# Twenty-one extra turns of a block of x on TensorE at the start of a two-layer decoder trunk

### What does this kernel compute?

```python
c_act = jax.nn.silu(c)
for i in range(DEPTH):                       # DEPTH = 2
    mod = (c_act @ ada_w[i] + ada_b[i])[:, None, :]
    sh1, sc1, g1, sh2, sc2, g2 = jnp.split(mod, 6, axis=-1)
    h = rms_norm(x, norm_mix_g[i]) * (1 + sc1) + sh1
    y = gla_mixer(h, ...) if i % 2 == 0 else moba_mixer(h, ...)
    x = x + g1 * y
    h = rms_norm(x, norm_mlp_g[i]) * (1 + sc2) + sh2
    x = x + g2 * sq_relu_mlp(h, mlp_w1[i], mlp_w2[i])
```

### What does the change do?

Three calls of a new helper stand in `first_norm` of TensorE: 3 turns after the first four products into columns, 4 after the second half of the second rows, and 14 at the end, ahead of the input projection. Each turns the same 128x128 block of x by the identity into PSUM bank 6, where nothing reads it.

```diff
+            def idle_products(n):
+
+                for _ in range(n):
+                    tr(ps[:, 6, 0:P], x[:, 0, 0:P], eye[:, :])
+
             def first_norm():
...
                 ada_rows(2, 0, 7)
                 pe.wait_ge(pos_cp, 1)
                 ada_cols(0, 4)
+                idle_products(3)
                 ada_rows(2, 1, 7)
+                idle_products(4)
                 pe.wait_ge(vec_ok, 1)
                 ada_cols(1, 5)
+                idle_products(14)
```

### What does the profiler show before the change?

One profiled execution on the slowest core, in us unless ns is written; L12 is line 12 of the kernel. 1 busy time (PEld: TensorE's weight loads), 2 busy tenths in 40 slices (PEclk: granted clock), 3 DMA queues, 4 the chain that ended last, 5 costly groups with the idle time before them and its releaser, 6 DMA issues.

```text
span 636.6 us, 9047 instructions
## 1 busy us (share of the span) xinstructions
PE 611.4 (96%) x3371; PEld 516.1 (81%) x3371; DVE 469.7 (74%) x654; ACT 341.7 (54%) x582; POOL 39.4 (6%) x65
## 2 busy tenths in 40 slices
PE   4699899899999999999999999999999999999997
PEld 2377788677888998998977788788789899899985
DVE  3747896988868978989887988766687555455455
ACT  4446536378545445435459687666954543544440
POOL 3030020100001100101100000000000000000000
PEclk9799899999999999999999999999999999999999
DMA  8999589885788998999964664345376555556501
GB/s 287 387 359 393 192 290 381 304 310 183 241 293 321 378 357 314 366 365 330 353 249 155 211 192 170 134 133 196 127 262 208 192 181 177 181 192 198 198 1 66
DMA packets 59084, 156.43 MB, mean 246 GB/s; under 512 B 2818, under 2 KB 3312, under 8 KB 59056
## 3 DMA queue, kind: packets, MB, share of 16 engines
q1 hardware_dynamic: 47296, 112.41, 50.0%
q0 software_dynamic: 11760, 43.67, 19.2%
HBM read 155.02 MB, written 1.05 MB: 245 GB/s over the span
## 4 chain that ended last, share of the span: by engine, by line
PE 78%; DVE 8%; issue 2%; ACT 2%; DVEq 0%; ACTq 0%
PE ps L507 13%; PE ps L508 13%; PE ps L509 13%; PE ps L704 7%; PE ps L703 7%; PE ps L702 7%; PE ps L514 4%; PE ps L516 3%; PE ps L515 3%; DVE w_lo L1435 1%; DVE spare L1435 1%; PE ps L626 1%; PE ps L635 1%; DVE arena L1600 1%; DVE x L1603 1%
## 5 line engine op out<-in xcount | busy, mean ns | idle before, releaser
L1049 ACT ACTIVATE w_hi<-w_raw 128x1024 fp32r<-128x1024 f32 x180 | 189.0, 1058 | 209.4 <-PE ps L509 105.5
L1435 DVE TENSOR_TENSOR w_lo<-w_raw,w_hi 128x1024 fp32r<-128x1024 f32 x180 | 218.0, 1221 | 97.2 <-ACT w_hi L1049 97.0
L704 PE MATMUL ps<-a_hi,w_lo 128*128 128x256 f32 x384 | 108.7, 283 | 0.0
L703 PE MATMUL ps<-a_lo,w_hi 128*128 128x256 f32 x384 | 108.7, 283 | 0.0
L702 PE MATMUL ps<-a_hi,w_hi 128*128 128x256 f32 x384 | 108.6, 283 | 0.0
L507 PE MATMUL ps<-w_hi,m_hi 128*128 128x512 f32 x256 | 100.3, 392 | 0.0
L508 PE MATMUL ps<-w_lo,m_hi 128*128 128x512 f32 x256 | 99.8, 390 | 0.0
L509 PE MATMUL ps<-w_hi,m_lo 128*128 128x512 f32 x256 | 99.7, 389 | 0.0
L507 PE MATMUL ps<-w_hi,a_hi 128*128 128x512 f32 x224 | 93.7, 418 | 6.0 <-DVE a_lo L1589 5.4
L508 PE MATMUL ps<-w_lo,a_hi 128*128 128x512 f32 x224 | 89.1, 398 | 0.0
L509 PE MATMUL ps<-w_hi,a_lo 128*128 128x512 f32 x224 | 89.0, 397 | 0.0
(11 more groups left out here) (203 smaller groups left out, 696.7 us busy)
## 6 DMA issues: line engine op xcount, KB each, us to landing
w_raw<-in_mlp_w_dram SPq DMA_DIRECT2D x64, 1024.0 KB, 5.5
ada_raw<-in_ada_w_dram POOLq DMA_DIRECT2D x40, 1024.0 KB, 6.8
w_raw<-in_gla_w_in_dram SPq DMA_DIRECT2D x12, 1024.0 KB, 15.5
w_raw<-in_moba_w_in_dram SPq DMA_DIRECT2D x12, 1024.0 KB, 7.2
ada_raw<-in_ada_w_dram SPq DMA_DIRECT2D x4, 1024.0 KB, 12.3
arena<-in_ada_w_dram SPq DMA_DIRECT2D x4, 1024.0 KB, 14.1
w_raw<-in_gla_w_out_dram SPq DMA_DIRECT2D x4, 1024.0 KB, 10.6
w_raw<-in_moba_w_out_dram SPq DMA_DIRECT2D x4, 1024.0 KB, 4.8
```

Source lines behind the costliest of these rows:

```text
L703: mm(o, w_hi[:, u, w], a_lo[:, a, :], start=False, stop=False)
L704: z = mm(o, w_lo[:, u, w], a_hi[:, a, :], start=False, stop=u == 3 and k == 1)
L1049: A(dst, w_raw[:, c // 2, c % 2], ACT.Copy).then_inc(hi_made, 1)
L1435: V.tensor_tensor(out, w_raw[:, c // 2, c % 2], w.bitcast(F32), ALU.subtract).then_inc(lo_made, 1)
```

### How long did it take before?

| | |
|---|---|
| time, median of 3 runs | 636.44 us (636.2 to 636.76) |
| the profiled execution: own time, span | 638.38 us, 636.6 us |
| TensorE (PE) busy | 611.4 us, 96% of the span |
| VectorE (DVE) busy | 469.7 us, 74% |
| ScalarE (ACT) busy | 341.7 us, 54% |
| mean granted TensorE clock | 0.992 of full speed |
| DMA | 156.43 MB, mean 246 GB/s |

### What was expected?

The prediction took full DMA engines, and the weights landing at 51.85 us, to bound the kernel's early part. 2.5 us gained and about 2.4 us waited out left 636.44 - 0.1 = 636.3 us, range 634.3 to 637.4 us.

### What happened to the run time?

The kernel needs nearly the same time, 0.28% more.

The changed kernel is slower: 639.00 us as the median of 20 runs (636.87 to 640.95), against 637.03 us of the kernel before in 20 runs (635.84 to 639.23). The ratio is 1.0028, with a 95% interval of 1.0019 to 1.0037, so about 1.8 us. Each kernel's own executions spread over 3 to 4 us; that spread is part of the story. The profiled execution took 640.26 us, with a span of 638.5 us.

What follows compares the result with a forecast made beforehand.

Steps and rivals of the forecast that it cites:

- 3, 4 and 14 of them take about 0.7, 0.9 and 3.2 us: In three TensorE waits at the start, products at 0.23 us each would fit to within 0.1 us each.
- The first unit's products at 2.4 GHz and a lead of 2.5 us at 30 us: The 12 products from 25.17 to 30.43 us would take half of 5.26 us, putting TensorE some 2.5 us ahead.
- That landing keeps its time: ScalarE's next weights at 51.85 us would land unchanged, since full DMA engines set it, whatever TensorE does.
- 2.5 us gained, about 2.4 us waited out again, and 0.1 us lost or won: TensorE's lead from the start would be lost waiting for the weights at 51.85 us, leaving 0.1 us.
- The way to slower: New TensorE waits for modulation rows at 28 to 37 us, clock falling there, gate 1.5 us late: 638.0 us; slower 0.11.

### Why was the prediction wrong?

It said 636.3 us, no change that counts, in a range of 634.3 to 637.4 us; measured were 639.00 us against 637.03 us. Of the 2.7 us between forecast and measurement 0.6 us are the kernel before itself, which the forecast took at 636.44 us.

The main cause, as far as the runs show it, is TensorE's clock behind two later waits, at 71 and at 121 us, where VectorE sets the time and TensorE idles. Behind such a wait the clock can go to 1.2 GHz, and each such fall costs 1.3 to 1.6 us in a stretch that TensorE bounds. In the one pair of traces before and after, the fall behind 71 us is in both; the fall behind 121 us is in the changed kernel alone and makes 1.57 us of the 1.9 us. In all six traces that have it, it costs 1.57 to 1.60 us. With turns of the identity in just these two waits the clock stayed at 1.00 there in the traces, and the kernels with and without the products came to 638.39 and 638.00 us: 0.39 us apart instead of 1.6 to 2.0 us. That filling had costs of its own, some 1.2 us by overrunning turns in the trace without the products and 0.7 us by later modulation weights in the trace with them, so the share of the waits is not known to better than half a microsecond or so. A second, smaller part is the start: at 80 us, where no fall had yet told on it, VectorE was 0.51 and 0.28 us behind in the two traces of the changed kernel.

How the products bring the falls about is not shown. TensorE comes earlier to the wait at 71 us and waits longer (1.73 and 1.75 us in the changed kernel, 1.38 us before), but behind a wait of 1.71 us with the 14 products alone there was no fall, and behind the 1.38 us there was one. The wait at 121 us was 2.13 us with a fall in the changed kernel, and 2.13 us without one in the kernel before; with turns at 150 us the unchanged start had that fall too. Nor is the trace with two falls the usual execution. In the changed kernel ten of the twenty have a mean clock of 0.996 or 0.997, while the trace with 40 products, which has the two falls and no low clock at the start, shows 0.994; so these ten had low time for about one fall in all, and yet their median is 638.95 us. That the products make falls more frequent is thus read from eight traces and from the runs with the waits filled; how often each fall occurs over the timed runs was not seen, since only one execution of a kernel has a trace that shows places.

Point by point:

- The turns were sized at 0.23 us each, so that "3, 4 and 14 of them take about 0.7, 0.9 and 3.2 us": the last term was mis-sized. The 14 took 1.73 us and left 1.72 us of the wait open. The sixteen turns of x that the size was read from had taken 0.23 us each; these took 0.12 us.
- The first unit's products at 2.4 GHz and a lead of 2.5 us at 30 us: the products did run at the upper level, 2.90 us for the twelve against 5.26 us. But in that execution the clock had fallen at 19 us already, the rows ran 1.89 us instead of 1.04 us, and the first product came 1.49 us later. The lead at 30 us was 0.87 us, and 0.22 us by 40 us.
- The piece of weights that ScalarE got at 51.85 us would land as before whatever TensorE does ("That landing keeps its time"): right in this trace. It came at 52.36 us, in an execution that was 0.54 us late from its first turn of x on. With 40 products and the later waits filled it came at 52.49 us though the first turn of x was only 0.03 us late, so it doesn't hold for any number of products.
- "2.5 us gained, about 2.4 us waited out again, and 0.1 us lost or won": this step failed. That the lead ends as waiting is right; that waiting is free is not. The waited time stands in front of TensorE's next stage and can take its clock away: a fall behind 121 us, 1.57 us, stood where the sum had 0.1 us lost or won. The profile before had a fall of this kind in it: its windows show a granted clock of 0.50 from 75 to 78 us, right behind the wait at 71 us. The sum had no term for another.
- The way to slower was named as new waits between 28 and 37 us with a fall there, 638.0 us. The kind was right and the place wrong: there was one new wait of 0.45 us at 36 us, and the clock was 1.00 from 23 to 73 us.

The low clock at the start, which the change was to mend, cost nothing that the runs show: with the 3 and 4 products alone the clock was low from 18 to 32 us, and that execution had the shortest span of all traces, 634.8 us. The Trainium skill, in "TensorE: Matmul & The Clock Gate", Part 1 on the HAM clock gate, says of the slow products at a kernel's start that their number varies from run to run of the same kernel. The stretch here lies later than a kernel's first products, and it varies too: the unchanged start had its low stretch from 23.4 to 30.2 us in one trace and from 18.3 to 32.0 us in another.

Still open: in the runs with 40 products nine executions have a mean clock of 0.996 or 0.997, so low time for about one fall, and eight of them yet take some 640 us; their traces were not seen. A loss of its own shows in the trace of the changed kernel with the filled waits, 4.0 us near 312 us. It begins with VectorE, which at 305.09 us has waited 4.25 us for modulation weights that made no wait at this place before; TensorE then waits 2.1 us for VectorE, and its clock falls. The times of single executions of other kernels, the unchanged one too, that lie about 4 us above the rest may have the same cause; that was not tested.

### What carries over to other kernels?

A low clock is worth mending only where TensorE sets the time of that stage: look first for what waits there ends last. A lead that is waited out later isn't neutral, for TensorE can pay for an idle stretch with the clock of the stage behind it; count the falls behind each later wait, before and after. Turns that fill a wait have a price too: here they overran it in one kernel, and in others the next thing in line, a landing of weights, took most of what they won. Where single executions differ by 4 us and falls come and go, one pair of traces shows a mechanism but not how often it strikes; the mean clocks of the timed runs say how far the trace is typical.

### What did the runs show of the hardware?

- A mean granted clock of 0.9998 over the runs with 40 products and filled waits went with 638.45 us; one of 0.989 in the kernel before, beside it, with 637.30 us. The mean clock did not order the kernels.
- A fall of the granted clock to 0.50 behind the wait at 121 us cost 1.57 to 1.60 us in each of six traces. The wait ahead of it was 2.13 us or more, and in two other traces a wait of 2.13 us had no fall behind it.
- A turn of a 128x128 f32 block by the identity takes 0.12 us in a row at the upper level (14 in 1.73 us, 17 in 2.02 us), and such turns held the clock: with 40 of them at the start, it stayed at 1.00 from the start to 74 us.
- Turns where TensorE hardly waits cost most of their time: 17 of them near 150 us, 2.02 us long, cost about 1.45 us in two traces.
